# Sample attention of a decode layer: keys and values by separate transfers, page numbers read ahead

### Which function is being tuned?

```python
def reference(...):          # one layer; B=8 sample sequences, one new token each, 1024 past positions
    ...
    # sample group (mix_sample)
    past_s = cache_s[page_table].reshape(DB, past, 2, NSA_KV_HEADS, HEAD_DIM)   # 8 pages of 128 rows per sequence
    ...
    win_all = jnp.concatenate([win_state, kv_w], axis=1)                        # 512 window rows per sequence
    o_b = nsa_attend(q, t, gate, k_c, v_c, cmp_end, k_sb, v_sb, overlap,
                     win_all[:, :, 0], win_all[:, :, 1], w_pos)
    ...

def nsa_attend(q, t, gate, k_c, v_c, cmp_end, k_sb, v_sb, overlap, k_w, v_w, w_pos):
    ...                                        # compressed scores, softmax, importance, top 8 blocks
    s = jnp.einsum('bqgrd,bgqnkd->bgrqnk', q, k_g, preferred_element_type=jnp.float32) * scale
    ...
    o_s = jnp.einsum('bgrqnk,bgqnkd->bqgrd', p_s.astype(v_g.dtype), v_g)
    s = jnp.einsum('bqgrd,bwgd->bgrqw', q, k_w, preferred_element_type=jnp.float32) * scale
    ...
    o_w = jnp.einsum('bgrqw,bwgd->bqgrd', p_w.astype(v_w.dtype), v_w)
    o = gate[..., 0, None] * o_c + gate[..., 1, None] * o_s + gate[..., 2, None] * o_w
```

### Which lines change?

Keys and values of a page are fetched by a transfer each. Keys of sequences 0 and 1 land in the two old slots, those of 2 to 7 in the slots that later hold the same sequence's values. Keys of sequence s from 4 on wait until s - 4 has been turned. Values are fetched in pairs (0 and 4, 1 and 5, ...), each pair once the keys of the second of them have been turned (k_tiles_turned, 3 per sequence), and are multiplied in that order. ScalarE issues its keys of sequences 0 and 1 ahead of the last activations of the second stage. SyncE and GpSimd take three pages each, ScalarE two. The page numbers of the third stage are read into registers during the first stage or ahead of the second; in the second stage a sequence's four numbers are read ahead of the wait for its buffer, and its loop is unrolled.

```diff
@@ -457,6 +457,8 @@
             for t in range(XT):
                 project(c, t)
 
+    act_pages = []
+
     def stage1_scalar(act):
         for dst, src in loads1[:2]:
             act.dma_start(dst, src).then_inc(ident_in, 16)
@@ -481,6 +483,11 @@
         for c in range(1, NC):
             for t in range(XT):
                 take_z(act, c, t)
+                if c == 7 and t < NB:
+                    act.wait_ge(const_in, ALL_CONST)
+                    act_pages.append([act.value_load(pages[0:1, PAGES * (t + 1) - ACT_PAGES + j:PAGES * (t + 1) - ACT_PAGES + j + 1],
+                                                     min_val=0, max_val=A["cache_kv_slc"].shape[1] - 1)
+                                      for j in range(ACT_PAGES)])
                 if 0 <= zn(c - 1, t) - 2 < 2 * XT:
                     square_v(act, zn(c - 1, t) - 2)
                 q = zn(c - 4, t)
@@ -695,9 +702,10 @@
         pool.wait_ge(oaT_ready, XT)
         load_raw(pool, 0, 1, raw_ready_pool)
         low_w_in(pool, 8)
+        which = pages_of(pool, SP_PAGES, POOL_PAGES)
         pool.wait_ge(z_ready, XT * (NC - 1))
         load_raw(pool, 1, 1, raw_ready_pool)
-        return chain
+        return chain, which
 
     def load_kaug(pool):
         pool.wait_ge(z_ready, XT * NC)
@@ -894,7 +902,7 @@
               .then_inc(w_cmp_ready if kv == 0 else wv_tslc_ready, 16)
 
     def stage2_sync(sp):
-        sp.wait_ge(const_in, ALL_CONST)
+        which = pages_of(sp, 0, SP_PAGES)
         sp.wait_ge(oaT_ready, XT)
         load_raw(sp, 0, 0, raw_ready)
         load_cmp_small(sp)
@@ -914,6 +922,7 @@
                     sp.wait_ge(kv_stored[slot], all_stores(slot))
                 src = O["p_kv_cmp"][0, 0].rearrange("(a r t) k g d -> r a (t k g d)", r=P, t=2)
                 sp.dma_start(raw[s % 2][:, :, :], src).then_inc(raw_ready[s % 2], 16)
+        return which
 
     def wait_raw_free(eng, s):
 
@@ -924,11 +933,11 @@
     def load_raw(eng, s, half, done):
 
         pool_rows = A["cache_kv_cmp"][0].rearrange("n (r t) k g d -> n r (t k g d)", t=2)
+        which = [eng.value_load(pages[0:1, s * PAGES + half + 2 * a:s * PAGES + half + 2 * a + 1], min_val=0,
+                                max_val=pool_rows.shape[0] - 1) for a in range(4)]
         wait_raw_free(eng, s)
-        with eng.Fori(0, 4) as a:
-            page = eng.value_load(pages[0:1, bass.ds(a * 2 + (s * PAGES + half), 1)], min_val=0,
-                                  max_val=pool_rows.shape[0] - 1)
-            eng.dma_start(raw[s % 2][64 * half:64 * half + 64, bass.ds(a, 1), :],
+        for a, page in enumerate(which):
+            eng.dma_start(raw[s % 2][64 * half:64 * half + 64, a:a + 1, :],
                           pool_rows[bass.ds(page, 1)].rearrange("o r c -> r o c")).then_inc(done[s % 2], 16)
 
     def sort_rows(eng, copy, s, a, done):
@@ -1069,6 +1078,9 @@
                     if s % 2 == 0 and w >= 2:
                         act.wait_ge(hid_summed, 2 * (w - 1))
                     take_pairs(lambda d, i: act.activation(d, i, ACT.Copy), n, pairs_odd)
+            if w == NW - 1:
+                for s in (0, 1):
+                    load_keys_act(act, s)
             hid_gelu(w)
 
     def stage2_vector(dve, chain):
@@ -1122,7 +1134,8 @@
 
     NTILE = 12
     KVS = NTILE * P
-    SP_PAGES, POOL_PAGES = 2, 4
+    SP_PAGES, POOL_PAGES = 3, 3
+    ACT_PAGES = PAGES - SP_PAGES - POOL_PAGES
     k_land = [0, REGC + 11264]
     in_hT = REGC + ARENA
 
@@ -1132,8 +1145,8 @@
     def kv_part(word):
         return work[:, word:word + KVS].rearrange("p (c n) -> p c n", c=NTILE)
 
-    k_rows = [kv_part(w) for w in k_land]
     v_rows = [kv_part(w) for w in v_hold]
+    k_rows = [kv_part(w) for w in k_land] + v_rows[2:]
     kTs = at(0, [2, NTILE * P])
     s_slc = at(0, [PAST + 1])
     s_win = at(1025, [513])
@@ -1169,8 +1182,10 @@
     pnT = at(13174, [2, 64])
 
     table_ready = sem("table_ready")
-    kv_in = [sem("kv_in0"), sem("kv_in1")]
-    kv_in_pool = [sem("kv_in_pool0"), sem("kv_in_pool1")]
+    kv_in = [sem("kv_in0"), sem("kv_in1")] + raw_ready
+    kv_in_pool = [sem("kv_in_pool0"), sem("kv_in_pool1")] + raw_ready_pool
+    kv_base, kv_base_pool = (0, 0, 64 * 4 + 16, 64 * 4), (0, 0, 64 * 4, 64 * 4)
+    KEYS_IN, KEYS_IN_POOL = 16 * (SP_PAGES + ACT_PAGES + 1), 16 * POOL_PAGES
     q_sorted, prep_turned, prep_taken = sem("q_sorted"), sem("prep_turned"), sem("prep_taken")
     cmp_scored, cmp_cols, cmp_turned, pc_ready = sem("cmp_scored"), sem("cmp_cols"), sem("cmp_turned"), sem("pc_ready")
     imp_summed = sem("imp_summed")
@@ -1180,37 +1195,57 @@
     p_turned, pT_taken, seq_valued = sem("p_turned"), sem("pT_taken"), sem("seq_valued")
     oT_taken, o_turned, ob_s_ready = sem("oT_taken"), sem("o_turned"), sem("ob_s_ready")
 
-    def stream_kv(eng, s, first, count, done):
+    def pages_of(eng, first, count):
+
+        eng.wait_ge(const_in, ALL_CONST)
+        return [[eng.value_load(pages[0:1, PAGES * s + first + j:PAGES * s + first + j + 1], min_val=0,
+                                max_val=A["cache_kv_slc"].shape[1] - 1) for j in range(count)] for s in range(NB)]
+
+    def load_pages(eng, s, kv, which, first, done):
 
         rows_of = A["cache_kv_slc"][0].rearrange("n t k g d -> n t k (g d)")
+        dst = (k_rows, v_rows)[kv][s]
+        for j, page in enumerate(which[s]):
+            eng.dma_start(dst[:, first + j:first + j + 1, :], rows_of[bass.ds(page, 1), :, kv].rearrange("o t c -> t o c"))\
+               .then_inc(done[s % 4], 16)
+
+    def load_window(act, s, kv):
+        win_of = A["state_win_kv"][0].rearrange("b (p c) k g d -> b p k c (g d)", c=4)
+        act.dma_start((k_rows, v_rows)[kv][s][:, 8:12, :], win_of[s, :, kv]).then_inc(kv_in[s % 4], 16)
+
+    def wait_keys_free(eng, s):
         if s == 0:
             eng.wait_ge(pairs_turned, 4 * NS)
         if s == 2:
             eng.wait_ge(hid_summed, 2 * NW)
             eng.wait_ge(cmp_summed, NW)
-        if s >= 2:
-            eng.wait_ge(k_tiles_turned, 3 * (s - 1))
-        a = work[:, k_land[s % 2]:k_land[s % 2] + 1]
-        dst = bass.AP(tensor=a.tensor, offset=a.offset,
-                      ap=[a.ap[0], [v_hold[s] - k_land[s % 2], 2], [P, NTILE], [1, P]])
-        with eng.Fori(0, count) as j:
-            page = eng.value_load(pages[0:1, bass.ds(j + (s * PAGES + first), 1)], min_val=0,
-                                  max_val=rows_of.shape[0] - 1)
-            eng.dma_start(dst[:, :, bass.ds(j + first, 1), :],
-                          rows_of[bass.ds(page, 1)].rearrange("o t k c -> t k o c")).then_inc(done[s % 2], 16)
-        return dst
-
-    def stream_last(act, s):
-
-        win_of = A["state_win_kv"][0].rearrange("b (p c) k g d -> b p k c (g d)", c=4)
-        dst = stream_kv(act, s, SP_PAGES + POOL_PAGES, PAGES - SP_PAGES - POOL_PAGES, kv_in)
-        for kv in range(2):
-            act.dma_start(dst[:, kv, 8:12, :], win_of[s, :, kv]).then_inc(kv_in[s % 2], 16)
-
-    def wait_stream(eng, s):
-
-        eng.wait_ge(kv_in[s % 2], 16 * (PAGES - POOL_PAGES + 2) * (s // 2 + 1))
-        eng.wait_ge(kv_in_pool[s % 2], 16 * POOL_PAGES * (s // 2 + 1))
+        if s >= 4:
+            eng.wait_ge(k_tiles_turned, 3 * (s - 3))
+
+    def wait_values_free(eng, s):
+
+        eng.wait_ge(k_tiles_turned, 3 * (s % 4 + 5))
+
+    VALUE_ORDER = [s for pair in range(4) for s in (pair, pair + 4)]
+
+    def load_keys_act(act, s):
+        wait_keys_free(act, s)
+        load_pages(act, s, 0, act_pages, SP_PAGES + POOL_PAGES, kv_in)
+        load_window(act, s, 0)
+
+    def load_values_act(act, s):
+        wait_values_free(act, s)
+        load_pages(act, s, 1, act_pages, SP_PAGES + POOL_PAGES, kv_in)
+        load_window(act, s, 1)
+
+    def wait_keys(pe, s):
+        pe.wait_ge(kv_in[s % 4], kv_base[s % 4] + KEYS_IN * (s // 4 + 1))
+        pe.wait_ge(kv_in_pool[s % 4], kv_base_pool[s % 4] + KEYS_IN_POOL * (s // 4 + 1))
+
+    def wait_values(pe, s):
+
+        pe.wait_ge(kv_in[s % 4], kv_base[s % 4] + KEYS_IN * 4)
+        pe.wait_ge(kv_in_pool[s % 4], kv_base_pool[s % 4] + KEYS_IN_POOL * 4)
 
     def load_tables(sp):
 
@@ -1219,17 +1254,24 @@
                              (head_pick, "head_pick", 64)):
             sp.dma_start(dst[0:n], C[name]).then_inc(table_ready, 16)
 
-    def stage3_sync(sp):
+    def stage3_sync(sp, which):
         for s in range(NB):
-            stream_kv(sp, s, 0, SP_PAGES, kv_in)
-            if s == 1:
-                sp.wait_ge(hid_summed, 2 * NW)
+            wait_keys_free(sp, s)
+            load_pages(sp, s, 0, which, 0, kv_in)
+            if s == 2:
                 sp.dma_start(t_slc[0:64], C["t_slc"][:, 0:PAST]).then_inc(wv_tslc_ready, 16)
                 sp.dma_start(t_win[0:64], C["t_win"][:, 0:512]).then_inc(wv_tslc_ready, 16)
-
-    def stage3_pool(pool):
+        for s in VALUE_ORDER:
+            wait_values_free(sp, s)
+            load_pages(sp, s, 1, which, 0, kv_in)
+
+    def stage3_pool(pool, which):
```

(33 more changed lines are left out.)

### Where does the old version spend its time?

One profiled execution on the slowest core, in us unless ns is written; L12 is line 12 of the kernel. 1 busy time (PEld: TensorE's weight loads), 2 busy tenths in 40 slices (PEclk: granted clock), 3 DMA queues, 4 the chain that ended last, 5 costly groups with the idle time before them and its releaser, 6 DMA issues.

```text
span 1726.1 us, 26703 instructions
## 1 busy us (share of the span) xinstructions
PE 1615.5 (94%) x9869; PEld 1393.1 (81%) x9869; DVE 809.0 (47%) x1506; ACT 497.7 (29%) x1038; POOL 491.7 (28%) x491
## 2 busy tenths in 40 slices
PE   7999999897679899998999999999999999999995
PEld 7989998684357677675769999889998899889993
DVE  5673211422227899995353333443335333453337
ACT  6222222221106676675243111211111111211112
POOL 3462332513115444452121211221113111221112
PEclk9999999997878999999999999999999999999998
DMA  5130225217220000003101211112111211112102
GB/s 202 51 152 26 77 64 130 86 57 216 78 68 7 5 4 4 4 1 147 37 1 50 62 37 37 36 45 65 36 36 36 64 46 36 36 36 73 36 12 99
DMA packets 97896, 99.04 MB, mean 57 GB/s; under 512 B 6776, under 2 KB 83161, under 8 KB 97721
## 3 DMA queue, kind: packets, MB, share of 16 engines
q1 hardware_dynamic: 79706, 77.61, 14.9%
q0 software_dynamic: 4880, 12.96, 2.6%
q10 hardware_dynamic: 13232, 7.41, 1.5%
HBM read 90.81 MB, written 11.34 MB: 59 GB/s over the span
## 4 chain that ended last, share of the span: by engine, by line
PE 82%; DVE 8%; issue 3%; ACT 2%; DMA 2%; POOL 2%; ACTq 1%; POOLq 0%; DVEq 0%
PE bankpair L2248 10%; PE bankpair L2250 10%; PE bankpair L2249 10%; PE bankpair L2275 5%; PE bankpair L2276 5%; PE bankpair L2277 5%; PE bankpair L365 4%; PE bankpair L366 4%; PE bankpair L369 4%; PE bankpair L1008 3%; PE bankpair L1788 3%; PE bankpair L1868 2%; PE bankpair L1869 2%; PE bankpair L1870 2%; PE bankpair L1757 2%
## 5 line engine op out<-in xcount | busy, mean ns | idle before, releaser
L2248 PE MATMUL bankpair<-h2T_high,w_high 128*128 128x344 f32 x1056 | 337.6, 320 | 0.0
L2250 PE MATMUL bankpair<-h2T_high,w_low 128*128 128x344 f32 x1056 | 337.1, 319 | 0.0
L2249 PE MATMUL bankpair<-h2T_low,w_high 128*128 128x344 f32 x1056 | 337.0, 319 | 0.0
L2299 POOL TENSOR_TENSOR w_low<-work,w_high 128x1024 fp32r<-128x1024 f32 x44 | 105.2, 2412 | 566.8 <-ACT w_high L2294 566.6
L2378 DVE TENSOR_TENSOR x_all<-x_all,bankpair 128x512 f32<-128x512 f32 (+1 forms) x396 | 251.8, 681 | 1.6
L2364 DVE TENSOR_TENSOR kT_space<-kT_space,bankpair 128x344 f32<-128x344 f32 x66 | 33.8, 513 | 451.3 <-ACT kT_space L2312 451.3
L2312 ACT ACTIVATE kT_space<-bankpair 128x344 f32<-128x344 f32 x66 | 30.2, 458 | 624.2 <-PE bankpair L2250 624.2
L2248 PEld LDWEIGHTS bankpair<-h2T_high,w_high 128*128 128x128 f32 x1056 | 198.6, 188 | 2.9
L2249 PEld LDWEIGHTS bankpair<-h2T_low,w_high 128*128 128x128 f32 x1056 | 198.2, 188 | 0.8
L2250 PEld LDWEIGHTS bankpair<-h2T_high,w_low 128*128 128x128 f32 x1056 | 198.4, 188 | 0.0
L365 PE MATMUL bankpair<-win_high,h_high 128*128 128x256 f32 (+2 forms) x648 | 187.6, 290 | 0.4 <-POOL win_low L530 0.4
(11 more groups left out here) (313 smaller groups left out, 2805.6 us busy)
## 6 DMA issues: line engine op xcount, KB each, us to landing
work<-in_w_gate SPq DMA_DIRECT2D x22, 512.0 KB, 5.0
work<-in_w_up SPq DMA_DIRECT2D x22, 512.0 KB, 6.3
work<-in_w_down SPq DMA_DIRECT2D x22, 512.0 KB, 3.8
x_all<-in_x_prompt SPq DMA_DIRECT2D x15, 512.0 KB, 11.1
work<-in_w_in SPq DMA_DIRECT2D x7, 1024.0 KB, 5.3
work<-in_cache_kv_cmp SPq DMA_DIRECT2D x32, 128.0 KB, 3.1
work<-in_cache_kv_cmp POOLq DMA_DIRECT2D x32, 128.0 KB, 3.5
work<-in_cache_kv_slc POOLq DMA_DIRECT2D x32, 128.0 KB, 3.8
```

The source lines that it names most:

```text
L2248: pe.matmul(out, wh, high, start=(k == 0), stop=False)
L2249: pe.matmul(out, wh, low, start=False, stop=False)
L2250: ins = pe.matmul(out, wl, high, start=False, stop=(k == KD - 1))
L2299: pool.tensor_tensor(w_low[s][x], w_raw[s][x], w_high[s][x].bitcast(F32), ALU.subtract).then_inc(gu_low, 1)
```

### How long did it take before?

| | |
|---|---|
| time, median of 3 runs | 1729.6 us (1726.56 to 1730.88) |
| time of the profiled execution | 1727.93 us |
| its span | 1726.1 us |
| TensorE (PE) busy | 1615.5 us, 94% |
| VectorE (DVE), ScalarE (ACT), GpSimd (POOL) busy | 809.0, 497.7, 491.7 us |
| chain that ended last, by engine | PE 82%, DVE 8%, issue 3%, ACT 2%, DMA 2%, POOL 2% |
| HBM read, written | 90.81 MB, 11.34 MB |

### What happened to the run time?

Faster: a run takes 1.4% less time than it did.

The kernel with the change took 1703.05 us (median of 4 runs, 1701.62 to 1706.4) beside 1728.76 us for the kernel before (4 runs, 1726.56 to 1730.88). The ratio is 0.9857, 95% interval 0.9838 to 0.9876: 24.7 us less by the ratio, 25.7 us by the medians. The profiled execution took 1706.4 us with a span of 1704.7 us.

A forecast was written before the change was run, and what follows sets the result against it. It took TensorE to be held by key transfers (two landing slots, half the bytes values) and by GpSimd's page loop in compression. Sum: 1729.6 - 16 - 3.6 = 1710 us, range 1704 to 1719.

The forecast's parts named there:

- The step on the key stage: Sample attention, turning and scoring keys of eight sequences: TensorE should not wait, 52.2 us becomes about 36 us, 16 us less.
- landing slots and value bytes ahead of the keys: Reason given for TensorE's waits in the key stage: two landing slots, and half of what lands is values nobody reads yet.
- doubled page transfers fit into the queues: Sample attention: with 128 page transfers for 64, values should land before or while the value products use them.
- six issues of 0.6 us per pair of values: ScalarE's queue in the sample attention: six transfers of 0.6 us for each value pair between its copies, which just fits.
- the compression stage, 3 to 4 us: Compression stage: with numbers read before the wait, four pages take about half of 7 us; TensorE gets 3 to 4 us back.
- The reads of page numbers in the projection stage: Projection stage: the 56 new reads lie off the path.
- The rival, values landing late for about 1732 us: Value products wait for each pair, some 22 us, as doubled transfers cost the queues as much each; slower given 0.02.

### Why was the prediction nearly right?

The forecast was faster, 1710 us with a range of 1704 to 1719. The measured median is 1703.05 us, 1 us under the range; the measured ratio 0.9857 on the time given before, 1729.6 us, is 1704.9 us, just inside. It forecast 19.6 us and 24.7 to 25.7 us came, so the direction held and the size was short.

**The main cause.** In the kernel before, TensorE turned and scored the keys of eight sequences in 52.1 us and needed 35: it waited four times between the first turning and the last, 13.7 us in all, and behind the first two of these waits it ran at a slow clock (granted 0.50 over the third turning, which took 2.79 us where others took 1.5). Two of the waits are 6.08 us and 2.57 us; the other two are these, the first of them put down to "issue", no releaser being seen:

```profile
426.57 2.29 PE L1264 MATMUL bankpair<-ident,work 128*128 128x128 f32 x12 [2.81 <-issue]
...
438.83 1.50 PE L1264 MATMUL bankpair<-ident,work 128*128 128x128 f32 x12 [2.23 <-DMA work<-in_state_win_kv]
```

After, the same work took 35.1 us without a wait, 17.0 us of the gain. Three things did it together; they are told by the time from the start of the first turning to the start of the eighth, added to the kernel before in this order. Page numbers read ahead of the transfers: 45.5 to 41.3 us. Keys by themselves, without the values' bytes, which are as many: 41.3 to 33.5 us. In this step the new split of pages, 1.6 us when it was tried alone, and the earlier issue of ScalarE's first keys, which was not tried alone, came in too. Four sequences outstanding in place of two: 33.5 to 28.4 us.

**The step on the key stage, 16 us by taking TensorE's work without waits, was right in size** (17.0 us). Its reason, landing slots and value bytes ahead of the keys, is only a part of it. It left out the third part: it counted reading ahead only in the compression stage, while the kernel before held two limits of the same length. GpSimd, with four pages of a sequence at about 1.6 us each, issued its last 24 pages without a pause over 1.52 us, so it hardly ever waited for a slot. With three pages in place of four and nothing else changed it did wait, 4.17 us at one place and 2.69 us at another, and the key stage stayed at 52.1 us. With the numbers read ahead and nothing else changed the key stage took 49.3 us, 2.8 us less, and the whole kernel 1722.65 us against 1728.75 us, 6 us less (outside the key stage no cause is shown). With everything else changed and the loops left in the sample attention the key stage took 47.8 us, only 4.3 us less than before. The 17.0 us needed both, and no share of it belongs to one of them alone.

**That doubled page transfers fit into the queues was right, but only thanks to the numbers read ahead.** The prediction took six issues of 0.6 us per pair of values as given and did not price the loop. With the loops put back in the sample attention and all else as after, the kernel took 1715.82 us (ratio 0.9933 to the kernel before, against 0.9857), because ScalarE's copies of turned keys stood behind its own issues: TensorE waited 2.63 and 4.84 us for them. The same showed when twelve transfers of values were put in one piece ahead of those copies: ScalarE copied nothing for 9.37 us and the kernel took 1717.37 us. The Trainium skill, page "PSUM — Partial Sum Buffer", section "Engine vs sequencer instructions", calls ScalarE's queue strictly first in, first out; the two traces agree. The Trainium skill, page "DMA: Bandwidth & Descriptors", section "Issuing engines are not separate DMA queues", says that the sequencer's time to start a transfer is usually small relative to the transfer. In this case it was not: on GpSimd the loop of the kernel before started one page of 128 KB every 1.55 to 1.6 us, with 3.8 us (median) from issue to landing.

**The step that was mis-sized is the compression stage, 3 to 4 us.** It measured 7.2 us (107.9 to 100.7 us between the traces), and 7 us of kernel time when only its loop was put back (1709.96 us against 1703.05 us; by the stage itself 6.3 us). The prediction counted half of the release-to-issue time of one group of four pages, 3.5 us. In fact those four took 2.31 us in place of about 7; the four behind GpSimd's long copy gained again, as 2.91 us of reads and 2.27 us of transfers replaced 6.5 us. TensorE's wait fell by 4.7 us, from 5.60 to 0.87 us. And once the wait was gone the clock did not fall: over the turning behind it the granted clock was 0.50 before and 1.00 after, so it took 2.04 us in place of 3.67 us, and the next small products 0.85 us less. The row with the slow turning was in front of me and was priced at nothing.

**The reads of page numbers in the projection stage lie off the path, as predicted**: up to the first turning of the compression stage the kernel after took 282.82 us against 283.60 us. For the sample attention they are 64 (24 on SyncE, 24 on GpSimd, 16 on ScalarE), not the 56 of the prediction.

**The rival, values landing late for about 1732 us, did not happen.** After the change the first product with values waited 0.83 us, for VectorE, as before, and the products took 34.1 us against 34.0 us.

**What the sum did not hold.** The key stage (17.0 us), the compression stage (7.2 us) and the short preparation between them (0.9 us) are 25.1 us, and the measured gain is 24.7 to 25.7 us. In the profiled executions the entry into the prompt attention was 3.1 us shorter and the prompt attention 6.7 us longer. Neither is shown to come from the change. The wait at the entry, for constants of 132 KB fetched beside 2 MB of weights, was 5.6 us in the kernel before, 2.6 us in the kernel after, and 4.3, 3.7, 3.9, 3.0, 2.0 and 1.6 us in the six kernels that were run beside them. The longer prompt attention is the clock: the windows below are from the kernel before, then from the kernel after, over that stage and over the same 20 matmuls in it, which in both traces follow waits of 0.61 and 1.53 us.

```profile
506.00:809.00 303.00, 277.19 (x1724) 208.98 (x1724) 251.81 (x493) 201.51 (x462) 136.13 (x172) 0.95 0.04 13
599.20:602.51 3.31, 3.31 (x20) 2.18 (x20) 3.05 (x6) 1.99 (x5) 2.93 (x5) 1.00 0.02 5
```

```profile
477.00:787.00 310.00, 284.27 (x1725) 214.59 (x1726) 253.59 (x496) 202.11 (x462) 136.65 (x172) 0.92 0.05 16
572.54:578.57 6.03, 6.03 (x20) 3.95 (x21) 3.12 (x6) 2.99 (x8) 2.94 (x5) 0.50 0.02 3
```

In a row stand the length, what each engine was busy (TensorE first), then the granted clock. The stage's instructions kept TensorE busy 7 us longer at a granted clock of 0.92 in place of 0.95; the 20 matmuls took 6.03 us at 0.50 in place of 3.31 us at 1.00. The profiled execution of after is the slowest of its four, 1706.4 us against 1701.62 to 1704.3 us, which fits. The stage took 300.6 to 306.1 us in the six other kernels, 306.1 us in the one with the key stage of the kernel after and the loop back in compression, and 306.1 us as well in one whose key stage took 47.8 us. Whether such dips are commoner behind the denser key stage stays open.

### What carries over to other kernels?

When an engine waits for a stream, price three things apart: the bytes that come ahead of what it needs, how many pieces may be outstanding, and what one issue costs the engine that issues it; here, one after the other and by the time from the first turning to the eighth, they were 7.8, 5.1 and 4.2 us. Limits of the same length hide each other, so taking one away alone tells little: the same read ahead was worth 2.8 us of the key stage when it came first and 12.8 us when it came last. Read the table entries that steer transfers into registers at a time when the engine has nothing urgent to do, above all on an engine that also computes, since there an issue stands ahead of the engine's own next instruction (a pair of values with its loops held ScalarE's queue for 6.6 us). When a wait goes, add to the gain what the clock took from the instructions behind it.

### What did the runs show of the hardware?

- A page step with its number read from memory (read 0.29 us, then register work, then the issue) took mostly 1.53 to 1.6 us on GpSimd, and 1.75 to 2.01 us in one group of four in the compression stage of the kernel before. With the number in a register it took 0.57 us for pages of keys or values, 64 KB (six in 3.46 us), 0.71 us for pages with both, 128 KB (four in 2.83 us), and 0.58 us for pages of the compression stage, also 128 KB (four in 2.31 us).
- Two page issues of ScalarE took 0.89 us in one place, in a window of 198 GB/s, and 3.71 us in another, in a window of 290 GB/s. The rate alone does not tell it, as another pair in the first window took 1.88 us; what holds an issue is not shown.

```profile
404.65 0.89 ACTq L1209 DMA_DIRECT2D work<-in_cache_kv_slc  x2
...
425.15 3.71 ACTq L1209 DMA_DIRECT2D work<-in_cache_kv_slc  x2
```

These are lines of the timeline of ScalarE's queue in the kernel after. In that trace the slow issues stood behind the last copy of the keys and cost nothing.

- After a wait of 4.65 or 5.60 us the next 16 transposes of the compression stage took 3.67 us at a granted clock of 0.50; after one of 0.87 us they took 2.04 us at 1.00.
